# Keys of an attention block transposed as 64-token halves in the two row halves of the array

### Which function is being tuned?

```python
h  = rms_norm(x, norm_g) * (1 + scale) + shift          # 4096 latent tokens
hc = rms_norm(ctx, norm_g) * (1 + cscale) + cshift      # 256 context tokens
k  = rms_norm((h @ w_k).reshape(B, L, 8, 64), k_norm_g)
ck = rms_norm((hc @ w_k).reshape(B, C, 8, 64), k_norm_g)
s_lat = einsum('brqhd,brjkhd->brhqjk', q_grid, k_window) * scale + bias
s_ctx = einsum('brqhd,bchd->brhqc', q_grid, ck) * scale
p = softmax over both;  out = p_lat @ v_window + p_ctx @ v_ctx
```

### What does the change do?

Each key turn of a full tile becomes eight transposes of 64 tokens instead of four of 128: tokens 0 to 63 in the lower row half of the array into bank 2, tokens 64 to 127 in the upper row half into bank 3. All key turns use this one pair of banks, so each waits for the split of the turn before it, and the first waits for three value copies where it waited for two. ScalarE reads both banks in one instruction; VectorE makes the low part in two instructions, one for each bank. The half tile has one half only, in bank 2. The queries keep whole transposes.

```diff
-B_TURN = (1, 2, 3)
+B_TURN = 2
...
-        return banks[:, turn_bank(t)].rearrange("p (h c) -> p h c", h=H // 2)[:, :, 0:width(t)], hi, lo
+        if t == HT:
+            return banks[:, B_TURN, 0:DA // 2].rearrange("p (h c) -> p h c", c=QH), hi, lo
+        return (banks[:, B_TURN:B_TURN + 2, 0:DA // 2].rearrange("p r (h c) -> p h r c", c=QH),
+                *(a.rearrange("p h (r c) -> p h r c", c=QH) for a in (hi, lo)))
...
-            def turn_heads(i, bank):
-
-                pe.wait_ge(qk_normed, i + 1)
-                w = width(i)
+            def turn_queries_of(t):
+
+                pe.wait_ge(qk_normed, TILES + t + 1)
                 for k in range(H // 2):
-                    last = nc.tensor.transpose(banks[:, bank, k * P:k * P + w], qkn[i % 2][0:w, k * P:(k + 1) * P],
-                                               ident[0:w, 0:w])
+                    at = slice(k * P, (k + 1) * P)
+                    last = nc.tensor.transpose(banks[:, TOK_BANKS[t], at], qkn[(TILES + t) % 2][:, at], ident[:])
                 last.then_inc(turned, 1)
 
             def turn_keys(t):
-                if t < 2:
-                    pe.wait_ge(v_copied, t + 2)
-                elif t == 2:
-                    pe.wait_ge(qk_normed, FIRST)
+
+                pe.wait_ge(qk_normed, t + 1)
+                if t == 0:
+                    pe.wait_ge(v_copied, 3)
                 else:
-                    pe.wait_ge(turned_split, t - 2)
-                turn_heads(t, turn_bank(t))
+                    pe.wait_ge(turned_split, t)
+                for k in range(H // 2):
+                    for part in range(width(t) // QH):
+                        rows, at = slice(part * QH, (part + 1) * QH), slice(k * QH, (k + 1) * QH)
+                        last = nc.tensor.transpose(banks[:, B_TURN + part, at], qkn[t % 2][rows, k * P:(k + 1) * P],
+                                                   ident[rows, rows])
+                last.then_inc(turned, 1)
...
-                nc.vector.scalar_tensor_tensor(
-                    out=lo, in0=src, scalar=cols[:, C_GK:C_GK + 1], in1=hi.bitcast(F32),
-                    op0=ALU.mult, op1=ALU.subtract).then_inc(turned_split, 1)
+                parts = [(lo, src, hi)] if t == HT else [(lo[:, :, r], src[:, :, r], hi[:, :, r]) for r in range(2)]
+                for low, turned_keys, high in parts:
+                    last = nc.vector.scalar_tensor_tensor(
+                        out=low, in0=turned_keys, scalar=cols[:, C_GK:C_GK + 1], in1=high.bitcast(F32),
+                        op0=ALU.mult, op1=ALU.subtract)
+                last.then_inc(turned_split, 1)
```

More of the change, by code:

```diff
@@ L134, in key_turns @@
     return late.index((t, job)) if (t, job) in late else t - 1 if job == "k" else None
-def turn_bank(t):
-    return B_TURN[(t + 1) % 3]
 def build_program(nc):
@@ L836, in turn_queries @@
                 for t in QUERY_TURNS.get(step, ()):
-                    turn_heads(TILES + t, TOK_BANKS[t])
+                    turn_queries_of(t)
             block_of_columns(NKV + KT, COL_BANKS, gate_free, gb_done, turn_queries)
```

### What did one profiled run look like?

One profiled execution on the slowest core, in us unless ns is written; L12 is line 12 of the kernel. 1 busy time (PEld: TensorE's weight loads), 2 busy tenths in 40 slices (PEclk: granted clock), 3 DMA queues, 4 the chain that ended last, 5 costly groups with the idle time before them and its releaser, 6 DMA issues.

```text
span 365.6 us, 6438 instructions; the slowest of 8 cores (365.1 to 365.6 us)
## 1 busy us (share of the span) xinstructions
PE 358.5 (98%) x2390; PEld 293.5 (80%) x2390; DVE 212.7 (58%) x474; ACT 180.6 (49%) x371; POOL 107.0 (29%) x96
## 2 busy tenths in 40 slices
PE   7999999999999999999999999999999999999996
PEld 7886678888888788888888887888887878888884
DVE  2365466586566715479566665333765767853652
ACT  4343235662555504445352866776666566662310
POOL 2100000433220111025259824555547636200000
PEclk9999999999999999999999999999999999999999
DMA  7999884265572453975957442565666545365232
GB/s 203 308 338 305 249 249 136 74 187 121 122 159 102 59 158 93 251 207 145 239 148 215 123 105 93 160 150 141 168 164 185 135 126 141 100 186 160 88 114 87
DMA packets 34679, 59.33 MB, mean 162 GB/s; under 512 B 12104, under 2 KB 16712, under 8 KB 33624
## 3 DMA queue, kind: packets, MB, share of 16 engines
q1 hardware_dynamic: 34648, 58.92, 58.5%
HBM read 54.84 MB, written 4.96 MB: 164 GB/s over the span
## 4 chain that ended last, share of the span: by engine, by line
PE 97%; DVE 1%; POOL 1%; issue 0%; ACT 0%; DVEq 0%; POOLq 0%
PE banks L364 24%; PE banks L366 23%; PE banks L365 23%; PE banks L906 6%; PE banks L688 5%; PE banks L871 5%; PE banks L885 4%; PE banks L710 2%; PE banks L669 2%; PE banks L658 1%; PE banks L657 1%; PE banks L852 1%; PE banks L723 1%; PE banks L916 0%; POOL x_rstd L580 0%
## 5 line engine op out<-in xcount | busy, mean ns | idle before, releaser
L1280 DVE TENSOR_TENSOR w_a<-w_raw,w_a 128x512 fp32r<-128x512 f32 x46 | 35.0, 775 | 37.9 <-ACT w_a L1006 37.7
L1006 ACT ACTIVATE w_a<-w_raw 128x512 fp32r<-128x512 f32 x64 | 38.5, 627 | 30.5 <-DMA w_raw<-weights 19.6
L364 PE MATMUL banks<-act_hi,w_a 128*128 128x512 f32 x128 | 51.5, 402 | 0.0
L366 PE MATMUL banks<-act_hi,w_a 128*128 128x512 f32 x128 | 50.0, 390 | 0.0
L365 PE MATMUL banks<-act_lo,w_a 128*128 128x512 f32 x128 | 49.9, 390 | 0.0
L605 POOL TENSOR_TENSOR bias<-mask,bias 128x360 f32<-128x360 f32 (+1 forms) x32 | 37.1, 1175 | 18.1 <-DMA bias<-bias_table 18.1
L577 POOL TENSOR_TENSOR h_rstd<-h_meansq,minus_half 128x8 f32<-128x8 f32 x14 | 23.9, 1709 | 52.1 <-DVE h_meansq L1326 52.1
L364 PE MATMUL banks<-w_a,act_hi 128*128 128x512 f32 x96 | 38.4, 400 | 0.0
L366 PE MATMUL banks<-w_a,act_lo 128*128 128x512 f32 x96 | 37.4, 390 | 0.0
L365 PE MATMUL banks<-w_a,act_hi 128*128 128x512 f32 x96 | 37.4, 390 | 0.0
L1571 DVE CUSTOM_DVE_ANT_0 scores<-banks,bias 128x616 f32<-128x616 f32 (+1 forms) x32 | 27.2, 855 | 16.7 <-PE banks L871 16.7
(11 more groups left out here) (146 smaller groups left out, 748.8 us busy)
## 6 DMA issues: line engine op xcount, KB each, us to landing
w_raw<-weights SPq DMA_DIRECT2D x72, 256.0 KB, 4.2
mod_blocks<-w_mod SPq DMA_DIRECT2D x8, 1024.0 KB, 10.5
w_gate<-w_gate SPq DMA_DIRECT2D x8, 512.0 KB, 6.1
bias<-bias_table SPq DMA_DIRECT2D x16, 240.0 KB, 3.3
bias<-bias_table SPq DMA_DIRECT2D x16, 180.0 KB, 3.1
x_t<-x_rows SPq DMA_DIRECT2D x5, 512.0 KB, 6.3
x_cols<-x_columns SPq DMA_DIRECT2D x5, 512.0 KB, 6.4
x_T<-x_first SPq DMA_DIRECT2D x4, 512.0 KB, 6.5
```

The source lines that it names most:

```text
L364: nc.tensor.matmul(bank, left[0], right[0], start=first, stop=False)
L366: return nc.tensor.matmul(bank, left[1], right[0], start=False, stop=last)
L1006: nc.scalar.activation(w_slot(n)[:, 0, :], raw[n % RAW][:], ACT.Copy).then_inc(w_hi, 1)
L1280: nc.vector.tensor_tensor(w[:, 1, :], raw[n % RAW][:], w[:, 0, :].bitcast(F32), ALU.subtract).then_inc(w_split, 1)
```

### How long did it take before?

| | |
|---|---|
| time, median of 3 runs | 367.64 us (367.51 to 368.28) |
| the profiled execution's own time | 367.35 us |
| its span on the slowest core | 365.6 us (all cores 365.1 to 365.6) |
| TensorE matmul busy | 358.5 us, 98% of the span |
| weight loads / VectorE / ScalarE / GpSimd busy | 80% / 58% / 49% / 29% |
| chain of waits, share by engine | PE 97%, DVE 1%, POOL 1% |
| whole transposes of keys and queries, L669, 128x128 | 52, busy 7.6 us, mean 272 ns |
| transposes of the half tile's keys, L669, 64x64 | 4, busy 0.5 us, mean 234 ns |
| starts of key turns 2 and 3 | 88.11 and 94.14 us |
| half transposes of the scores, L885 | 352 in three shapes, mean 216 to 227 ns |

### What was predicted before the run?

The prediction took TensorE to bound the kernel: a 0.6 us wait at the first key turn plus 1.1 us for nine full turns gave 1.7 us, from 367.64 to 369.3 us, range 368.0 to 370.2.

### Did it help?

New time over old: 1.0047, so close to no change.

| | before | changed |
|---|---|---|
| median of 6 runs | 367.66 us (367.51 to 368.28) | 369.51 us (369.31 to 369.93) |
| ratio | | 1.0047, 95% interval 1.0037 to 1.0058 |
| profiled span, slowest core | 365.6 us (core 7) | 367.5 us (core 4) |
| span of core 4 | 365.5 us | 367.5 us |
| TensorE matmul busy | 358.5 us | 359.6 us |

The account below looks back on a forecast made before the run.

Parts of the forecast that it names:

- TensorE sets the pace, the other engines do not enter: Whole kernel: TensorE, busy 98% of the span, sets the time; VectorE's second instruction and the single bank pair have slack.
- The wait of the first turn: First key turn: needing bank 3, TensorE stands about 0.6 us until ScalarE's first value copy ends at 76.77.
- What a turn in halves costs: Each full key turn: 0.09 + 0.45 + 0.26 = 0.80 us in halves against 0.67 whole, 0.13 more.
- Nine full turns at that price: All nine full key turns, at 0.13 us more each, give 1.1 us; the half tile's turn is unchanged.
- The wait would not be given back: After the first key turn: nothing later gives back TensorE's wait of about 0.6 us.
- The strongest way to the other side: Full turns take 0.62, giving back about 0.5 us; early store swallows the wait: 367.1 us; faster by over 0.2%: 0.09.

### Why was the prediction right, and where its terms were off?

The forecast was 369.3 us (368.0 to 370.2), slower by the sum of a new wait of TensorE and dearer turns. Measured were 369.51 us against 367.66. The direction and both mechanisms held. Both terms were mis-sized, in opposite ways.

**The main cause.** Two things cost the 1.85 us, somewhat over half and somewhat under half of it. On the core that ends last the first key turn now waits for the copy of the third value tile out of bank 3: 0.94 us idle, and 1.12 us more for that turn in all, its dearer shape included. And each full turn in 64-row halves takes 0.59 us where a whole one takes 0.45. The nine turns after the first add 0.8 us together, on each of the eight cores. With whole transposes put back and the rest of the change kept, the wait stayed (1.05 us) and the turns went back to 0.45. With the first turn alone whole, the wait was gone and the others stayed at 0.59.

**TensorE sets the pace, the other engines do not enter.** Right. VectorE's work for a full turn rose from one instruction of 0.75 us to two of 0.48, and each turn had to wait for the split of the one before. TensorE waited for neither, on no core. The one wait for another engine, for ScalarE's copy at the first turn, was a term of its own.

**The wait of the first turn, forecast at 0.6 us.** Right in kind, too small: the turn started 1.0 us later than it could have. The step that failed is the size, 0.61 for one copy that began just as the turn did. It was read from the one core that ended last before, and that core was an average one. In the kernel before, core 4 had

```profile
76.29 0.60 PE L669 MATMUL banks<-ident,qkn 128*128 128x128 f32 x4
76.64 1.22 ACT L1075 ACTIVATE v_sb<-banks 128x512 f32<-128x512 f32 x2 [3.03 <-DMA v_rows<-v_sb]
```

so its copy would end 0.97 after the turn's start, and core 4 is the one that ended last in the changed kernel. Over the cores the copies began from 0.5 before that turn to 0.4 after it, as the store landed. Which core is late is not fixed: core 2, whose copy began 0.14 after the turn in the kernel before, waited as long as core 4 in the changed one, and in the six runs of the changed kernel it was core 3, 4 or 5 that ended last, twice level with another. In the changed kernel core 1 had its copy at 75.33 and its first turn cost 0.81 instead of 1.67. That is 0.9 of the 1.4 us by which its span (366.1 us against core 4's 367.5) is shorter; the rest lies ahead of that turn. The forecast also left out 0.12 from the copy's end to TensorE's start.

**What a turn in halves costs, forecast at 0.13 more.** Right: 0.14. The gain inside the turn was foreseen (0.46 for eight halves against 0.60 for four whole), and so was the loss at both ends. From the start of the last product to the start of the turn it is 0.32 instead of 0.23, and from the end of the transposes to the second product 0.27 instead of 0.07. Extra transposes in the kernel before show that this loss belongs to the change of shape and not to the number of instructions. One more whole transpose ahead of each turn cost 0.11 us, and one more of 64 rows, with half the columns, 0.34. The Trainium skill, page "TensorEngine Tiling (Array Packing)", section "Tiling Modes", says that going over to another tiling mode drains TensorE, while another tile of the same mode does not. The weight loads agree with it: they run ahead under the product before a whole turn, and start only with the turn (0.32 after that product's start) before halves.

**Nine full turns at that price, forecast at 1.1 us.** Too much, and nine times 0.13 would have been 1.2. The failed step is to multiply one turn's price by nine without looking at what stands next to each. Six turns paid 0.14. Turn 2 and, apart from its wait, turn 0 paid 0.10. A 128-row transpose comes between them and the products; that this is the reason is argued, not tested. Turn 4 got 0.19 cheaper, since the small 64-row transpose behind it had paid for the change of shape alone before. Together with turn 0's share that makes 0.9, not 1.1.

**The wait would not be given back.** Right: the times of the ten turns differ by 1.9 us on core 4 and its spans by 2.0. Behind the first turn no core made up for any of it: each took 0.6 to 0.9 us more, which is the price of the other turns.

**The strongest way to the other side** was that leaving the halves costs no more than leaving whole transposes, so that a turn takes 0.62 from its start and not 0.67, and that the store lands early. It did not come. The way out of the halves took 0.27, as it did after the half tile's 64-row turn in the kernel before (0.26), and the store landed late on the core that ended last.

That the total came within 0.2 us of the forecast is partly luck: the wait was 0.3 to 0.4 too small and the turns 0.2 too large.

### What carries over to other kernels?

Count changes of shape, not instructions. In this kernel an excursion to 64-row work between products of whole rows cost 0.29 us at its two ends (0.09 going in, 0.20 coming out), and four transposes in halves gained only about half of that back. Use it in long runs or beside work of the same shape. By the steps of this kernel (0.11 us from one whole transpose to the next, 0.06 to 0.07 from one pair of halves to the next) it would break even at some seven or eight whole transposes in a row; that is an estimate, and no run tried it.

When a buffer is to be used earlier, look up when it comes free on every core, and when the transfer that holds it was issued. Here the copies behind one store began between 0.5 us before and 0.4 us after the first turn, depending on the core, and the latest core sets the time. And for a small cost that repeats, look at the neighbours of each occurrence before multiplying.

### What did the runs show of the hardware that was not expected?

- The two row halves run side by side even when the program gives all four transposes of one and then all four of the other: 0.47 us for the eight in that order, 0.46 alternating, and 0.46 for four in one row half alone. The transposes start in four pairs, 0.01 us apart within a pair, where four in one row half alone start 0.06 to 0.11 apart. So the second row half's first transpose had started within 0.06 us of the first one's, if the pairs are lower and upper half; the records don't name the rows. The Trainium skill, page "TensorE: Matmul & The Clock Gate", Part 3, says that matmuls start and end strictly in program order. The four pairs in this run speak against that for starts, but as the rows aren't named they do not prove it.
- One 64-row transpose of 64 columns, put in between whole-row work, costs 0.34 us, three times a whole one of 128 columns (0.11).
- A store of one value tile took 4.98 us to land, and the time at which ScalarE could go on behind it differed by 1.45 us among the cores of one run (75.33 to 76.78).
